# Encoder layer on eight cores: order of the loads around the output projection, finer waits in the down projection, earlier loads for the memory branch

**Profiler page.** The page is one execution under the profiler, slowest core; times in us unless marked ns, Lnnn a source line. Parts: engine busy times, 40 slices in busy tenths (PEclk is TensorE's granted clock), DMA queues, the critical chain, the costliest instruction groups (busy, mean ns, idle before and its releaser), DMA issues.

```text
span 2578.2 us, 33243 instructions; the slowest of 8 cores (2571.1 to 2578.2 us)
## 1 busy us (share of the span) xinstructions
PE 2452.3 (95%) x12108; PEld 1065.5 (41%) x12108; DVE 1086.5 (42%) x1685; ACT 935.6 (36%) x1216; POOL 51.5 (2%) x100
## 2 busy tenths in 40 slices
PE   5999989999999997799999997999999999999998
PEld 2444443333333333344444443444444444444443
DVE  2666678888887754532222221431212121112211
ACT  3666459999999954311111111211001001100100
POOL 1000000000000000000000000000000000000000
PEclk8999999999999998899999998999999999999999
DMA  9999332000000043153443445524334334334342
GB/s 183 178 188 185 74 51 51 26 25 26 18 17 1 1 99 65 33 99 66 78 86 66 78 89 161 98 43 89 66 70 95 66 66 91 73 66 86 78 98 98
DMA packets 27423, 201.35 MB, mean 78 GB/s; under 512 B 2944, under 2 KB 3200, under 8 KB 15104
## 3 DMA queue, kind: packets, MB, share of 16 engines
q0 software_dynamic: 13824, 153.26, 32.4%
q1 hardware_dynamic: 13440, 45.97, 5.6%
HBM read 344.09 MB, written 8.39 MB: 137 GB/s over the span
## 4 chain that ended last, share of the span: by engine, by line
PE 89%; DMA 4%; DVE 3%; ACT 2%; issue 2%; POOL 0%; DVEq 0%; ACTq 0%; SPq 0%; POOLq 0%
PE psum L274 86%; PE psum L428 2%; ACT arena L717 2%; DMA arena<-memT 1%; DMA arena<-xT_own 1%; DMA arena<-xT_all 1%; DVE arena L986 1%; PE psum L300 1%; PE psum L277 0%; DVE arena L1410 0%; DVE arena L1237 0%; ACT L717 0%; DVE arena L1248 0%; DVE arena L1302 0%; DVE arena L1415 0%
## 5 line engine op out<-in xcount | busy, mean ns | idle before, releaser
L274 PE MATMUL psum<-arena 128*128 128x512 bf16 (+3 forms) x10820 | 2387.0, 378 | 101.2 <-ACT arena L717 32.4
L274 PEld LDWEIGHTS psum<-arena 128*128 128x128 bf16 (+1 forms) x10820 | 1028.5, 100 | 1402.8 <-issue 287.5
L717 ACT ACTIVATE arena<-psum 128x1024 bf16<-128x1024 f32 (+1 forms) x798 | 674.3, 877 | 1219.8 <-PE psum L274 1168.5
L986 DVE TENSOR_TENSOR arena<-arena 128x512 f32<-128x512 f32 (+6 forms) x958 | 642.0, 682 | 470.0 <-ACT arena L717 415.8
L986 DVE TENSOR_TENSOR arena<-arena,psum 128x512 f32<-128x512 f32 x288 | 197.8, 687 | 809.2 <-PE psum L274 734.9
L717 ACT ACTIVATE arena<-arena 128x512 f32<-128x512 f32 (+6 forms) x180 | 158.6, 902 | 199.6 <-DVE arena L986 122.4
L717 ACT ACTIVATE arena<-psum,arena 128x256 f32<-128x256 f32 (+4 forms) x213 | 76.0, 433 | 48.1 <-PE psum L274 38.7
L1162 DVE RECIPROCAL arena<-psum 128x128 f32<-128x128 f32 x64 | 60.4, 948 | 3.7 <-PE psum L274 3.7
L717 ACT ACT_TABLE_LOAD x25 | 32.1, 1283 | 55.9 <-DVE arena L1237 20.7
L428 PE MATMUL psum<-arena 128*32 128x512 bf16 x512 | 51.2, 390 | 0.0
L428 PEld LDWEIGHTS psum<-arena 128*32 128x32 bf16 x512 | 13.2, 93 | 54.3 <-issue 54.3
(11 more groups left out here) (41 smaller groups left out, 141.1 us busy)
## 6 DMA issues: line engine op xcount, KB each, us to landing
arena<-wp POOLq DMA_DIRECT2D x16, 2048.0 KB, 15.0
arena<-wup POOLq DMA_DIRECT2D x16, 2048.0 KB, 14.1
arena<-wdn POOLq DMA_DIRECT2D x16, 2048.0 KB, 14.3
arena<-xT_all POOLq DMA_DIRECT2D x30, 1024.0 KB, 11.9
arena<-wq SPq DMA_DIRECT2D x16, 512.0 KB, 12.4
arena<-xT_own SPq DMA_DIRECT2D x16, 512.0 KB, 3.5
arena<-wout POOLq DMA_DIRECT2D x4, 2048.0 KB, 16.1
arena<-xT_own SPq DMA_DIRECT2D x8, 1024.0 KB, 24.3
```

The source lines that it names most:

```text
L274: return pe.matmul(out, lhsT=lhsT, rhs=rhs, start=start, stop=stop)
L717: return act.activation(out=out, in_=in_, func=func, **kw)
L986: return dve.tensor_tensor(out=out, in0=in0, in1=in1, op=op)
```

**Timings so far.**

| | us |
|---|---|
| time, median of 3 runs (2583.45 to 2679.09) | 2583.64 |
| the profiled execution's own time | 2579.76 |
| its span on the slowest core (cores: 2571.1 to 2578.2) | 2578.2 |
| TensorE busy, share of the span | 2452.3 (95%) |
| VectorE busy / ScalarE busy | 1086.5 / 935.6 |
| load of a 2 MB tile of `wout`, issue to landing, median of 4 | 16.1 |
| load of 1 MB of x into `xres`, median of 8 | 24.3 |
| load of 0.5 MB of x early in the attention, median of 16 | 3.5 |
| load of `memT` (2 MB) / of `wmkv` (4 MB) | 34.0 / 34.8 |
| TensorE's idle time before each of the four down projections | 1.69, 1.79, 1.79, 1.79 |

**Computes.**

```python
h = rms_norm(x, norm_mix)
q, k, v, zg, qm, gate_logits = split(h @ w_in)
y_attn = self_attention(rope(rms(q)), rope(rms(k)), v) @ w_attn_o   # 8 heads, 2 kv heads, 8192 keys
y_gmlp = chunked_gmlp(gelu(zg), sgu_norm, w_spatial, b_spatial) @ w_gmlp_o
mem_n  = rms_norm(mem, mem_norm)                                    # 256 memory tokens
y_mem  = memory_attention(qm, mem_n, w_mem_kv) @ w_mem_o            # km, vm = split(mem_n @ w_mem_kv)
g_a, g_g, g_m = split(sigmoid(gate_logits))
merged = g_a * y_attn + g_g * y_gmlp + g_m * y_mem
x = x + merged @ w_out                                              # output projection
h2 = rms_norm(x, norm_ffn)
x = x + square(relu(h2 @ w_ffn_up)) @ w_ffn_down                    # up and down projection, 8192 wide
```

**Modification.** The load of x into `xres` begins when the last gate matmul is done, the first half of its channels ahead of the last merge, the second half behind it; its second token half waits for ring tile 18. Ring tile 18 (the third weight tile of the output projection), and `wo4` behind it in the same queue, wait for the second of the x loads. The first two down blocks of each group wait for each squared tile by itself. `memT` is loaded when the last unit of the attention has used the first half of `V`, and the first half of `wmkv` after the last scores of heads 0 to 3.

```diff
@@ tensor_program, attention
             if gp == NP - 1:
                 m.then_inc(sg("attn_av"), 1)
+            elif ui == NU - 1 and gp == 15:
+                m.then_inc(sg("v_half"), 1)
@@ mem_proj
-            w.wait_ge(sg("d_wmkv"), 16)
+            w.wait_ge(sg("d_wmkv0"), 16)
+            w.wait_ge(sg("d_wmkv1"), 16)
@@ down_block
-            w.wait_ge(sg("hid"), 32 * (b // 32 + 1))
+            G = b // 32
             w.wait_ge(sg("xdown"), b - 1)
             for j in range(16):
+                if b % 32 < 2:
+                    w.wait_ge(sg("hid"), t * 8 + j + 1 if G == 0 and j < 8 else 32 * G + 2 * j + t + 1)
                 i = mm(bank(2 + b % 2), wt[:, j, cc * 128:(cc + 1) * 128], hid[:, j, t * 512:(t + 1) * 512], j == 0, j == 15)
@@ gpsimd_program, ring_load
             elif m < OUT0:
                 w.wait_ge(sg("br_mm"), 6 * (m + 1))
+                if m == OUT0 - 1:
+                    w.wait_ge(sg("d_xres10"), 16)
@@ gpsimd_program
+        w.wait_ge(sg("scores"), 12 * NP)
+        load(wmkv[:, 0:8], wmkv_d[:, 0:8, :], sg("d_wmkv0"))
         w.wait_ge(sg("scores"), NG)
-        load(wmkv, wmkv_d, sg("d_wmkv"))
+        load(wmkv[:, 8:16], wmkv_d[:, 8:16, :], sg("d_wmkv1"))
@@ sync_program
-        w.wait_ge(sg("attn_av"), NU)
+        w.wait_ge(sg("v_half"), 1)
         load(memT, memT_d, sg("d_mem"))
-        w.wait_ge(sg("br_mm"), 96)
-        w.wait_ge(sg("merged"), 32)
+        w.wait_ge(sg("gate_mm"), 96)
         for t in range(2):
             for cg in range(4):
+                if cg == 2:
+                    w.wait_ge(sg("merged"), 32)
+                if t == 1:
+                    w.wait_ge(ring_sem(18), ring_val(18))
                 load(xres[:, 4 * cg:4 * cg + 4, t * 512:(t + 1) * 512], xT_own[t][:, 4 * cg:4 * cg + 4, :], sg(f"d_xres{cg}{t}"))
```

**Outcome.** Run time went down by 1.3%.

The changed kernel takes 2548.76 us (median; 2546.97 to 2574.17), 0.9867 times the kernel before (95% interval 0.9822 to 0.9913). Its profiled execution took 2548.64 us; the slowest core's span fell from 2578.2 to 2547.1 us. In some executions of every kernel a few cores run about 20 to 30 us longer than the others, which makes the upper end of this range and widens the intervals.

What follows compares the result with a forecast made beforehand. Around the output projection the kernel waits for data, elsewhere the change acts TensorE bounds it. 20 + 6.5 + 0.5 = 27 us off 2583.64 gives 2556.5 us, 8 times in 10 between 2549 and 2567.

Steps and rivals of the forecast that it cites:

- one stall in the output projection: Output projection: TensorE stands still for 22.38 us while the first addition of x waits 31.60 us for its loads.
- the down projection: Four groups each start after a 1.69 to 1.79 us gap; tile-by-tile waits give 7 us less a little, summed as 6.5.
- the memory branch: Memory tokens hold ScalarE up by only 1.27 us; earlier arrival gives 0 to 1.3 us, summed as 0.5.
- the main cause: Output projection: 8 MB of x loads are issued behind 4 MB of weight tiles, so the addition of x waits.
- the earlier start: Before the output projection: first half of x starts as the last gate matmul ends, some two us earlier, with queues empty.
- The term for the output projection: Output projection: most of 24 us comes back, with 20 us likeliest.
- new waiting for the postponed weights: Output projection: holding back two weight tiles until 2 MB of x land costs 0 to 8 us of waiting.
- the third tile: Output projection: third weight tile starts by about 1544 us, takes 16.1 us, wanted 28 us after 1532.8 us: just in time.
- The reason given for the stall: Output projection: while the addition waits for x, TensorE fills its six banks, then stands still for 22.38 us.
- The slack for the first load: Output projection: the first MB of x lands well before the six banks are full, 21 us.
- The slow matmuls after the stall: Output projection: the next 23 matmuls take 284 ns each instead of 216 ns, 1.6 us more.
- The added waits: Down projection: 128 added waits take a little off the 7 us gained there.

**Why the prediction was right, and where its sizes were off.**

The prediction said: faster, but by about 1%, 2556.5 us with a range of 2549 to 2567, as a sum of 20 us from one stall in the output projection, 6.5 from the down projection and 0.5 from the memory branch. The kernel takes 2548.76 us, 0.9867 times before: the direction and the main cause were right. The gain of 27 us was put too low: it is 34.9 us by the median times and 31.1 by the spans of the two profiled executions, of which the one of before was quicker than its median (2579.76 against 2583.64 us). The median lies 0.24 us under the range; 0.9867 times 2583.64 us is 2549.3, just inside it.

**The main cause.** The loads of x for the residual addition no longer share the transfer engines with 4 MB of weights that nobody needs yet. With those two weight tiles held back until 2 MB of x had landed, and nothing else changed, the output projection fell from 141.42 to 120.38 us (median of the cores), and the whole change has 120.33. With x started early but the weights not held, it stayed at 129.40 us and TensorE still idled 5.18 to 8.86 us. So it is the hold that counts; the earlier start, which the prediction named in the same breath, gives some 12 us when it is alone and at most 2.60 us on top of the hold (0.05 by the medians).

**The term for the output projection was too small.** It was put at 20 us and measured 22.25 on the slowest cores. The prediction allowed 0 to 8 us of new waiting for the postponed weights; there was none on any core. 2 MB of x landed 11.7 us after their issue, not 14 (6.9 to 12.2 over the cores), so the weights were issued 8.95 us after the projection's first matmul and not 11.2 (1544 less 1532.8); the third tile landed 18.7 us later, where 16.1 had been reckoned, at 1558.9 us and about 3 us before the ninth block.

**The reason given for the stall was wrong in one step.** "TensorE fills its six banks and then stands still" would take 21 us. In the kernel before it stopped after three blocks:

```profile
1532.83 10.52 PE L274 MATMUL psum<-arena 128*128 128x512 bf16 x48 [1.99 <-DVE arena L986]
```

48 matmuls are three blocks of 16. The kernel places the sum of squares of block u-2, one matmul, behind block u in TensorE's stream, and it needs the finished addition of x. So the sum of block 0 held up blocks for which three more banks were free. The slack for the first load was 10.5 us, half of what was reckoned. It was enough: the first addition at 1536.68 us waited for TensorE alone, and on the one core where it waited for x it began 4.6 us after the first matmul, without stopping TensorE. That the shorter slack would do had not been reckoned; here the forecast was lucky.

**The slow matmuls after the stall were counted as won, and partly were not.** The 1.6 us by which the first matmuls after the long gap were slower did go with the gap. But on six of eight cores of the changed kernel the output projection begins at the lower clock after a gap of only 1.99 to 2.02 us, and its 543 matmuls take 119.0 us against 117.4 and 117.5 on the two others. In the kernel before that was so on four cores, not on the slowest. So on the slowest cores the 1.6 us won behind the long gap and the 1.7 us lost at the start cancel, and 22.38 us of gap come to the 22.25 measured.

**The down projection** was put at 6.5 us and measured 7.71 on the slowest core, 7.00 by the medians with that part done alone. The added waits, for which half a microsecond was taken off, cost nothing that can be seen. The gaps account for 7.06 us of the 7.71; the other 0.6 lies in TensorE's rows themselves, which add up to 871.03 us before (96.85 + 3 x 221.17 + 110.67) and 870.40 after. That this is the drain and refill of TensorE's stream at each gap is likely, but no run shows it apart.

**The memory branch** was read rightly from the 1.27 us that ScalarE waited, and not from the 34 us of the transfer: done alone it gave 1.24 us on the core that had been the slowest and 0.14 us by the medians, since four of the eight cores had not waited for the tokens at all.

**What to carry to other kernels.**

When a bulk prefetch and a small urgent load share the transfer engines, issuing the urgent one first is not enough: keep the prefetch out of the queue until the urgent load has landed, if the prefetch has slack. Price a transfer that lies on the chain of waits by how long its reader waited, not by how long it took. And when an engine stalls, count what it did before it stopped: one dependent instruction in its stream can cut the slack that the buffers seem to give.

**What the runs showed of the hardware.**

Two queues that both have work got equal numbers of packets, not equal bytes. With x started early and the weights not held it was 207 and 207 in 20 us, in the kernel before 176 and 176 in 17 us. A packet of the weights, which are cast on the way, had 15.1 KB and one of x 2.0 KB, so x moved at 21 KB per us (21 GB/s), though with the weights' queue nearly idle it reached 335 GB/s (1570 to 1580 us of the changed kernel). The Trainium skill, "DMA: Bandwidth & Descriptors", section "SWDGE vs HWDGE vs iDMA", gives at most 4096 B as the preferred size of a packet on the kind of queue that GpSimd fills. The measurement differs here, as far as the profile counts packets in the same way.

The granted clock of TensorE fell to its lower level, 0.50 (1.2 GHz), in the long gap before. It also fell after gaps of about 2 us, on some cores and not on others with the same instructions. Rows of busy times by stretch (first the stretch and its length, then TensorE and the other engines, the granted clock, the transfer share and GB/s), two of the kernel before and one of the changed kernel:

```profile
1530.00:1540.00 10.00, 8.01 (x38) 3.51 (x37) 1.38 (x2) 0.60 (x1) 1.05 (x2) 1.00 0.63 110
...
1550.00:1560.00 10.00, 0.00 (x0) 0.00 (x0) 0.00 (x0) 0.00 (x0) 0.00 (x0) 0.50 1.01 175
```

```profile
1530.00:1535.00 5.00, 3.73 (x10) 1.44 (x11) 0.91 (x2) 0.00 (x0) 0.00 (x0) 0.66 0.80 209
```

A gap of 1.99 us ends at 1532.83 us in the first and at 1531.27 us in the last: the core before keeps the full clock, the core after has 0.66 on average over the stretch. So a difference of a microsecond or two between single cores need not be the change's.
